# A loop over eight experts written out, with an early gather and a scatter in four pieces

**Trace summary.** How to read it: one execution, slowest core, us unless ns; L and a number is a source line. 1 busy time by engine, 2 the same in 40 slices (tenths; PEclk the granted TensorE clock), 3 DMA queues, 4 the chain that set the end, 5 groups by cost and what they waited for, 6 DMA issues and landing times.

```text
span 1880.5 us, 31855 instructions
## 1 busy us (share of the span) xinstructions
PE 1725.5 (92%) x11902; PEld 1544.8 (82%) x11902; DVE 1273.3 (68%) x1766; ACT 1001.7 (53%) x1553; POOL 167.9 (9%) x137
## 2 busy tenths in 40 slices
PE   5987979999698898999999999999999999999997
PEld 5766869999666787898888888888898888898996
DVE  6815445554372443887787787787787787787885
ACT  3433224343433222676676676676576676676774
POOL 5523000000642400000000000000000000000000
PEclk8988999999899799999999999999999999999998
DMA  6420023545232005598798798798797798798892
GB/s 219 163 90 34 1 101 135 188 180 183 103 131 91 33 1 201 189 367 318 265 369 308 270 370 301 264 367 310 270 367 307 290 363 305 267 370 308 330 364 80
DMA packets 40697, 431.14 MB, mean 229 GB/s; under 512 B 4912, under 2 KB 5040, under 8 KB 5728
## 3 DMA queue, kind: packets, MB, share of 16 engines
q1 hardware_dynamic: 40496, 428.89, 60.7%
q0 software_dynamic: 48, 0.13, 0.1%
HBM read 427.95 MB, written 1.05 MB: 228 GB/s over the span
## 4 chain that ended last, share of the span: by engine, by line
PE 86%; DVE 5%; issue 4%; ACT 2%; POOL 2%; DMA 0%; DVEq 0%; SPq 0%; ACTq 0%
PE bank L903 34%; PE bank L912 16%; PE bank L822 7%; PE bank L465 6%; PE bank L833 3%; PE bank L754 3%; PE bank L452 2%; PE bank L922 2%; PE bank L942 1%; POOL ring_low L412 1%; PE bank L435 1%; PE bank L968 1%; PE bank L548 1%; DVE uT L1458 1%; PE bank L562 1%
## 5 line engine op out<-in xcount | busy, mean ns | idle before, releaser
L903 PE MATMUL bank<-w_high,x_high 128*96 128x256 f32 x3584 | 695.1, 288 | 38.3 <-DVE x_high L1843 25.4
L903 PEld LDWEIGHTS bank<-w_high,x_high 128*96 128x96 f32 x3584 | 528.2, 168 | 59.6 <-issue 42.8
L1836 DVE TENSOR_TENSOR ring_low<-ring,w_high 128x1024 fp32r<-128x1024 f32 x256 | 302.2, 1222 | 52.2 <-ACT w_high L1362 52.2
L903 PE MATMUL bank<-ring_low,x_high 128*96 128x256 f32 x1024 | 296.2, 289 | 0.0
L1362 ACT ACTIVATE w_high<-ring 128x1024 fp32r<-128x1024 f32 x256 | 255.8, 1050 | 0.0
L1836 DVE TENSOR_TENSOR lent_low<-lent,w_high 128x1024 fp32r<-128x1024 f32 x192 | 226.5, 1221 | 30.4 <-ACT w_high L1362 30.4
L1412 ACT ACTIVATE hcol<-bank 128x96 fp32r<-128x96 f32 x224 | 56.4, 252 | 339.9 <-PE bank L968 339.9
L903 PE MATMUL bank<-lent_low,x_high 128*96 128x256 f32 x768 | 216.3, 282 | 0.0
L1362 ACT ACTIVATE w_high<-lent 128x1024 fp32r<-128x1024 f32 x192 | 191.9, 1050 | 0.0
L903 PEld LDWEIGHTS bank<-ring_low,x_high 128*96 128x96 f32 x1024 | 173.9, 170 | 7.9
L912 PE MATMUL bank<-down_odd_high,hcol 128*96 128x512 f32 x448 | 165.7, 410 | 1.0 <-DVE hcol L1882 1.0
(11 more groups left out here) (305 smaller groups left out, 3009.7 us busy)
## 6 DMA issues: line engine op xcount, KB each, us to landing
ring<-in_moe SPq DMA_DIRECT2D x128, 1536.0 KB, 8.5
lent<-in_moe SPq DMA_DIRECT2D x96, 1536.0 KB, 8.5
ring<-in_ffn SPq DMA_DIRECT2D x22, 1536.0 KB, 6.5
ring<-in_w_in SPq DMA_DIRECT2D x18, 1536.0 KB, 6.1
ring<-in_w_out SPq DMA_DIRECT2D x4, 1536.0 KB, 6.1
ring<-in_w_out SPq DMA_DIRECT2D x2, 1024.0 KB, 4.9
cst<-in_const SPq DMA_DIRECT2D x1, 1360.5 KB, 9.3
ring<-in_w_in SPq DMA_DIRECT2D x2, 576.0 KB, 3.9
```

Source lines behind the costliest of these rows:

```text
L903: last = mm(bank[4 + par][0:CAP, 0:2 * P], x_high[:, x, at:at + CAP], w[y], start=(q + k + x + y == 0), stop=(q == 1 and k == 3 and x == 1))
L1836: tt(half(low_slot(c % MRING), q), half(slot(c % MRING), q), w_high[:, c % 2, q, :], ALU.subtract).then_inc(S("low_ready"), 1)
```

**Timings so far.**

| what | value |
|---|---|
| timed runs, median | 1877.16 us |
| profiled execution, span | 1880.5 us |
| TensorE matmul busy | 1725.5 us (92%) |
| VectorE busy | 1273.3 us (68%) |
| ScalarE busy | 1001.7 us (53%) |
| weights' queue, share of 16 DMA engines | 60.7% |
| HBM read | 427.95 MB |
| gate-up of a chunk inside an expert, 24 matmuls | 2.83 us |
| gate-up of the first chunk of an expert (at 1027.37 us) | 5.43 us |
| granted TensorE clock, 1028 to 1032 us | 0.50 of full |
| subtraction that makes the low part of half the tokens (L1843) | 0.55 us |

**Task.**

```python
def swiglu(h, w_gate, w_up, w_down):
    return (jax.nn.silu(h @ w_gate) * (h @ w_up)) @ w_down

def moe_swiglu(h, w_router, w_gate, w_up, w_down):
    logits = jnp.einsum('bsd,de->bse', h, w_router, preferred_element_type=jnp.float32)
    top_val, top_idx = lax.top_k(logits, TOP_K)
    gates = jax.nn.softmax(top_val, axis=-1)
    combine = jnp.sum(jax.nn.one_hot(top_idx, N_EXPERTS, dtype=jnp.float32) * gates[..., None], axis=-2)
    combine = combine.astype(h.dtype)
    out = jnp.zeros_like(h)
    for e in range(N_EXPERTS):
        out = out + combine[..., e:e + 1] * swiglu(h, w_gate[e], w_up[e], w_down[e])
    return out
```

**Change tried.** The hardware loops over experts become code written out, on TensorE, ScalarE and VectorE, and so does the loop of the weight loads. A second token buffer, in the space of `ypad`, alternates with the first. The two halves of the gather for the next expert move to chunks 15 and 18, the transpose of the weights to chunk 22, and the scatter of an expert is four pieces in chunks 2, 5, 8 and 11 of the next. ScalarE takes both halves of an expert's result.

```diff
+SCATTER_AT, GATHER_AT, TURN_AT = (2, 5, 8, 11), (15, 18), 22
-        x_high = rounded("x_high", "uT", [P, 2, KB * CAP])
+        x_parts = rounded("x_even", "uT", [P, 2, KB * CAP]), rounded("x_odd", "ypad", [P, 2, KB * CAP])
...
-            with sp.Fori(0, NM // MRING - 1) as it:
-                for s in range(MRING):
-                    sp.wait_ge(S("down_done"), it * MRING + (FT + s + 1))
-                    sp.dma_start(slot(s), w_moe[bass.ds(it * MRING + (MRING + s), 1)].rearrange("a p n -> p (a n)"))\
-                      .then_inc(S(f"moe{s}_loaded"), 16)
+            for c in range(MRING, NM):
+                sp.wait_ge(S("down_done"), FT + c - MRING + 1)
+                sp.dma_start(slot(c % MRING), w_moe[c]).then_inc(S(f"moe{c % MRING}_loaded"), 16)
...
 TensorE
+                def gather(e, q):
+                    pe.wait_ge(S("pick_ready"), e + 1)
+                    if e >= 2:
+                        pe.wait_ge(S("h_added"), 4 * (e - 1))
+                    for k in range(4 * q, 4 * q + 4):
...
+                def scatter(e, j):
+                    if j == 0:
+                        pe.wait_ge(S("gt_taken"), e + 1)
+                        pe.wait_ge(S("yrow_ready"), e + 1)
+                    if j >= 2:
+                        pe.wait_ge(S("h_added"), 4 * e + j - 1)
+                    for i in range(2):
+                        k = 2 * j + i
+                        last = mm(bank[j % 2][:, i * T:(i + 1) * T], yrow[0:CAP, k * P:(k + 1) * P],
+                                  gT[0:CAP, :], start=True, stop=True)
+                    last.then_inc(S("scatter_done"), 1)
...
-                with pe.Fori(0, NE - 1) as e:
-                    for c in range(2, ET + 2):
-                        step(e, c)
+                gate_up_g(0)
+                for c in range(NM):
+                    e, i = c // ET, c % ET
+                    if c + 1 < NM:
+                        gate_up_g(c + 1)
+                    if e >= 1 and i in SCATTER_AT:
+                        scatter(e - 1, SCATTER_AT.index(i))
+                    if e + 1 < NE and i in GATHER_AT:
+                        gather(e + 1, GATHER_AT.index(i))
+                    if i == TURN_AT:
                         turn_weights(e)
...
 ScalarE
-                with act.Fori(0, NE - 1) as e:
-                    for c in range(2, ET + 2):
-                        step(e, c)
+                for c in range(NM):
+                    e, i = c // ET, c % ET
+                    act.wait_ge(S("gate_up_done"), FT + c + 1)
+                    act.wait_ge(S("act_ready"), FT + c - 1)
+                    a(silg[0:CAP, c % 2, :], bank[4 + c % 2][0:CAP, 0:P], ACT.Silu).then_inc(S("silu_done"), 1)
+                    if e >= 1 and i == 1:
+                        take_result(e - 1)
+                    if c + 2 < NM:
+                        round_weights(c + 2)
+                    if e + 1 < NE and i in GATHER_AT:
+                        round_tokens(e + 1, GATHER_AT.index(i))
+                    if i == TURN_AT:
                         take_weights(e)
...
 VectorE
-                with dve.Fori(0, NE - 1) as e:
-                    for c in range(2, ET + 2):
-                        step(e, c)
+                    if c + 2 < NM:
+                        rest_of_weights(c + 2)
+                    if e + 1 < NE and i in GATHER_AT:
+                        rest_of_tokens(e + 1, GATHER_AT.index(i))
+                    if e >= 1 and i in SCATTER_AT:
+                        add_result(e - 1, SCATTER_AT.index(i))
```

More of the change, by code:

```diff
@@ L892, in gathered_experts, with gate_up_g @@
             def gathered_experts():
-                def gate_up_g(slot, par, parts):
+                def gate_up_g(c):
+                    slot, par, x_high = c % MRING, c % 2, x_parts[c // ET % 2]
+                    if c % ET == 0:
+                        pe.wait_ge(S("x_low_ready"), 2 * (c // ET) + 4)
+                    if c >= 2:
+                        pe.wait_ge(S("act_ready"), FT + c - 1)
                     for q in range(2):
-                        pe.wait_ge(S("low_ready"), parts + (2 * FT + q))
+                        pe.wait_ge(S("low_ready"), 2 * FT + 2 * c + q + 1)
                         for k in range(4):
@@ L905, in gate_up_g, with down_g @@
                     last.then_inc(S("gate_up_done"), 1)
-                def down_g(slot, par, first, final):
-                    w = d_high[par], down_half(low_slot(slot))
+                def down_g(c):
+                    par = c % 2
+                    w = d_high[par], down_half(low_slot(c % MRING))
+                    pe.wait_ge(S("down_low_ready"), FT + c + 1)
+                    pe.wait_ge(S("hcol_low_ready"), c + 1)
+                    if c >= ET and c % ET == 0:
+                        pe.wait_ge(S("yrow_ready"), c // ET)
                     for b in range(2):
@@ L912, in down_g @@
                             last = mm(bank[6 + b][0:CAP, :], hcol[:, par, x, :], w[y][:, b * 512:(b + 1) * 512],
-                                      start=(first and x + y == 0), stop=(final and x == 1),
+                                      start=(c % ET == 0 and x + y == 0), stop=(c % ET == ET - 1 and x == 1),
                                       skip_group_check=True)
                     last.then_inc(S("down_done"), 1)
-                def gather(e):
+                def gather(e, q):
                     pe.wait_ge(S("pick_ready"), e + 1)
-                    for k in range(KB):
+                    if e >= 2:
+                        pe.wait_ge(S("h_added"), 4 * (e - 1))
+                    for k in range(4 * q, 4 * q + 4):
                         for t in range(NT):
-                            last = mm(bank[k // 4][:, (k % 4) * CAP:(k % 4 + 1) * CAP],
+                            last = mm(bank[q][:, (k % 4) * CAP:(k % 4 + 1) * CAP],
                                       utok[:, t, k * P:(k + 1) * P],
                                       pick[:, t, :], start=(t == 0), stop=(t == NT - 1))
-                        if k % 4 == 3:
-                            last.then_inc(S("gather_done"), 1)
+                    last.then_inc(S("gather_done"), 1)
                 def turn_weights(e):
                     pe.wait_ge(S("pickw_ready"), e + 1)
+                    if e + 1 < NE:
+                        pe.wait_ge(S("x_low_ready"), 2 * (e + 1) + 4)
+                    else:
+                        pe.wait_ge(S("h_added"), 4 * e)
                     for t in range(NT):
@@ L933, in turn_weights @@
                     last.then_inc(S("gt_done"), 1)
[L935 to L958, removed]
-                        turn_weights(e)
[L960 to L965, removed]
+                def scatter(e, j):
[9 more added lines that the diff above has]
+                    last.then_inc(S("scatter_done"), 1)
@@ new lines, in gathered_experts @@
+                for q in range(2):
+                    gather(0, q)
+                gate_up_g(0)
[8 more added lines that the diff above has]
+                    if i == TURN_AT:
+                        turn_weights(e)
+                    pe.wait_ge(S("act_ready"), FT + c + 1)
@@ L966, in step @@
                     if c >= 2:
-                        pe.wait_ge(S("hcol_low_ready"), e * ET + (c - 1))
+                        pe.wait_ge(S("hcol_low_ready"), c - 1)
                     nc.tensor.transpose(bank[2 + c % 2][:, 0:CAP], hrow[0:CAP, c % 2, :],
@@ L970, in step @@
                     if c >= 1:
[L971 to L984, removed]
-                with pe.Fori(0, NE - 1) as e:
-                    for c in range(2, ET + 2):
-                        step(e, c)
[L988 to L995, removed]
+                        down_g(c - 1)
+                down_g(NM - 1)
+                for j in range(4):
+                    scatter(NE - 1, j)
             pe.wait_ge(S("first_loaded"), 32)
@@ L1355, in _, with round_weights @@
                     use_ln_exp()
-            def round_weights(e, c):
-                act.wait_ge(S(f"moe{c % MRING}_loaded"), e * (16 * ET // MRING) + 16 * (c // MRING + 1))
+            def round_weights(c):
+                act.wait_ge(S(f"moe{c % MRING}_loaded"), 16 * (c // MRING + 1))
                 if c >= 2:
-                    act.wait_ge(S("gate_up_done"), e * ET + (FT + c - 1))
+                    act.wait_ge(S("gate_up_done"), FT + c - 1)
                 for q in range(2):
                     a(w_high[:, c % 2, q, :], half(slot(c % MRING), q), ACT.Copy).then_inc(S("high_ready"), 1)
-            round_weights(0, 0)
-            round_weights(0, 1)
+            round_weights(0)
+            round_weights(1)
             act.wait_ge(S("sel_ready"), 1)
@@ L1378, in _, with round_tokens @@
             with act.If(most < CAP + 1):
[L1379 to L1383, removed]
+                def round_tokens(e, q):
+                    act.wait_ge(S("gather_done"), 2 * e + q + 1)
```

(104 more changed lines are left out.)

**Effect.** The kernel now needs 4.3% less time.

The kernel after took 1798.49 us (median of four runs, 1795.75 to 1799.62) against 1876.68 us before (median of four, 1873.46 to 1879.61). The two medians differ by 78 us, a ratio of 0.9583; the ratio on record, to which the 95% interval of 0.9544 to 0.9589 belongs, is 0.9566, or 81 us less. The profiled execution has a span of 1797.7 us, against 1880.5 us.

A forecast was written before the change was run, and what follows sets the result against it. The prediction took TensorE to set the pace inside an expert, with time lost at the turns, and weight transfers as the tight resource. Its sum was 1877.2 - 84 + 11 = 1804 us, range 1794 to 1824 us.

The forecast's parts named there:

- That the turns hold the loss, and that the inside of an expert would stay as it was: Experts: TensorE paces chunks of 4.31 us, busy 22.00 of 22 us; the loss lies at the turn to the next expert.
- the 128.1 us that the prediction added up as work at full speed: One expert of 140.06 us: 28 chunks 120.7, gather 3.54, scatter twice 1.73, weight transposes about 0.4 us.
- Seven turns with 12.0 us each: Turns between experts: late-gather stall and loop turn lose 12.0 us each time; seven turns give at most 84 us.
- What comes back, 1.5 us per expert and 0.5 us at the end: Inside experts: added VectorE and ScalarE work costs 10.5 us, plus 0.5 us at the end; 11 us in the sum.
- The weight transfers would hold: Weight DMA in experts: 44.0 MB over 129.6 us asks for 340 GB/s, against 368 GB/s at 0.96 busy.
- fetching the written-out code would slow the chunks: Counter-case: all 224 chunks grow by 0.4 us, adding 90 us, about 1890 us; chance of slower 0.03.
- That the stall came with the token buffer that is still being read: Turn: tokens gathered one chunk early into a buffer still read, so rounding stalls TensorE; gate-up behind takes 5.43 us.

**Why the prediction was right, and where three of its steps were off.**

**The cause.** The kernel after takes 1798.49 us and the kernel before 1876.68 us, for two reasons: the hardware loops over the experts stopped the engines at each of six jumps back, and the late gather stalled TensorE at each of seven turns. With the expert loops of the kernel before written out and nothing else changed it took 0.9758 of its time, 45 us less. With the whole change but the gather, its rounding and the transpose of the weights put back at the end of the expert it took 0.9759, where the whole change takes 0.9566: the early place is worth 36 us. With the whole change but the scatter put back in one chunk it took 0.9559, the same as the whole change: the spread is worth nothing that can be measured. 45 and 36 us make 81 us, as the ratio 0.9566 does; the two medians differ by 78 us. The intervals leave 6 to 9 us either way on each part. In the profiled executions, counted from the first gate-up of the experts, the parts are 46.2 and 34.6 us of 84.0 us; the remaining 3.2 us are not assigned. What the loop of the weight loads and the taking of both halves by ScalarE did was not tried alone.

**That the turns hold the loss, and that the inside of an expert would stay as it was: right.** Inside an expert the chunk was read at 4.31 us before and takes 4.30 us after, with TensorE busy throughout. From expert to expert the mean was 140.35 us and is 127.45 us, close to the 128.1 us that the prediction added up as work at full speed.

**Seven turns with 12.0 us each: near in its sum, in part by luck, and wrong in its count.** The prediction read 12.0 us of loss at one turn and multiplied it by seven. The loss has two parts with different counts. The gather's stall came seven times: 132.85 us per expert with only the loops written out against 127.45 us after, 5.4 us, makes 38 us. The loop edge came six times, since the seventh time the loop is left, and there the trace of before shows the gate-up starting right behind the scatter. With 7.5 us each (140.35 against 132.85) that is 45 us. Together 83 us, near the 84 us of the prediction: the loss was 12.9 us at six turns and 5.4 us at the seventh, so a size that was too small made up for a count that was too large.

**What comes back, 1.5 us per expert and 0.5 us at the end: mis-sized.** The prediction gave this back for the scatter's additions and the rest of the work put inside the expert. It measured none per expert: the period is 127.45 us, not above 128.1 us. VectorE is busy 20.40 of 22 us in a stretch with two pieces of the scatter (1028 to 1050 us), but the weights' low parts are made about a chunk ahead, and TensorE waited for nothing from 1000 to 1140 us. This is the term by which 1804 us was too high: without its 11 us the sum would have been 1793 us. That the measured 1798.49 us lies between fits the spread of executions: the medians differ by 78 us, the two profiled executions by 84.0 us in the experts.

**The weight transfers would hold: right.** The need was put at 340 GB/s; the trace after has 346 GB/s over an expert, with 0.92 of the DMA engines busy. That fetching the written-out code would slow the chunks, which the prediction held against itself at 0.4 us per chunk, did not come about: a chunk takes 4.30 us, no "issue" wait is in TensorE's chain from 1000 to 1150 us, and the two instruction queues moved 1.78 MB after against 2.13 MB before.

**That the stall came with the token buffer that is still being read: wrong as a reason.** The prediction named both the late place of the gather and the single buffer. With two buffers and the late place TensorE waited 3.4 us for the tokens as before, and the gate-up behind it took 4.61 us at a clock that fell to half. The late place alone makes the stall, as the rounding of the tokens queues behind that of the next chunk's weights. The second buffer is what permits the early place, as the tokens of the running expert are read up to its last chunk.

**The edge.** The instructions on both sides of the edge are the same ones that run without a gap once written out, and VectorE stood 7.0 to 7.6 us at each jump back and not at all where the loop was left. That the jump back makes the wait is shown. The Trainium skill, "Runtime: NRT & Kernel Launch", section "Instruction fetch mechanics", states that a taken branch whose target lies outside the small window of fetched pages has to fetch that page by DMA before it can go on. The traces agree with that: at each of the six edges two packets of one instruction queue (q8) and three of another (q14) were moved within 11 to 12 us, none of either where the loop was left, and with VectorE's loop alone written out q14 had none at five edges and one at the sixth. That the engine waits for just these packets is inferred from their time and not shown.

**The clock.** At the turn at 1027 us in the kernel before, TensorE had been idle for 3.5 us; its granted clock fell from 1.00 to 0.50 about 1.2 us before the gate-up started and stayed there through it, and at 1.2 GHz the 24 matmuls took 5.43 us instead of 2.83 us. At four of the seven turns, with the same idle time, they took 4.6 us. After 1.87 us of idle at the edge at 1047 us the clock fell to 0.50 too, in the middle of the gate-up. So behind the gather the slow clock cost 1.8 to 2.6 us beside 3.4 to 3.5 us of waiting. The prediction had it inside the 12.0 us, so it was not a miss.

**What to carry to other kernels.**

Where one engine runs without gaps inside a loop body, compare one period of the whole loop with the sum of its pieces: what is missing lies at the edge or at the hand-over, and it is worth its length plus the slow clock behind it. Count each kind of stall by itself; a jump back comes once less often than the body runs. Work that feeds the next body belongs several chunks ahead of its use, as its rounding queues behind the running chunk's; how the body's results are drained matters little while the tight engine doesn't wait for them.

**What the runs showed of the hardware that was not expected.**

- The jump back of a long loop body cost VectorE 7.0 to 7.6 us and TensorE 1.6 to 2.7 us of waiting ahead of its gate-up, and leaving the loop nothing. With VectorE's loop alone written out 23 of the 45 us were gained.
- Three packets of the instruction queue q14 stand at each of the six jumps back. None stands there where the loop is left. With VectorE's loop alone written out there is none at five of the edges and one at the sixth.
- A chunk took 4.32 us in four of the six passes of the hardware loop and 4.30 us in the other two. It took 4.30 us with all three loops written out, and also with VectorE's alone, where TensorE kept its loop. Over an expert the difference is about 0.5 us. So TensorE's loop alone does not make the difference; what does was not found.
- The gate-up behind the gather's stall took 5.43 us at the first three turns of the kernel before and 4.58 to 4.59 us at the other four, though the idle time ahead of it was 3.5 us each time. With the loops written out it took 4.39 to 4.60 us. At the turn at 1027 us before, the clock was at half for 6.8 us, from 1.2 us ahead of the gate-up; with the loops written out, at 1015 us, for 3.4 us, from the start of the gate-up. Why it fell early and stayed longer at some turns stays open; the length of the idle time does not tell them apart.
